# Adding the two halves of each attention head with a 0/1 matrix on TensorE

## The edit

The four folds become uses (`F`) of the `pj_ps` banks. For each head pair two float32 matmuls, each with a 128 by 128 window of a 0/1 matrix as weights and `o_acc` as the moving side, put the sums of the halves of both heads into one bank. ScalarE makes the squares and `ma_hi` from the bank, VectorE makes `ma_lo` from it, and the bank is free when `ma_lo` is done. The tiles `a_f` and `turned_half` go. The first weight loads of the next stage wait for the last fold in place of the last addition. Parts of the diff that only declare tiles and semaphores are left out.

```diff
@@ -131,6 +131,9 @@
     finished = len(finish_at)
+    for j, p in finish_at.items():
+        s, at, work = steps[len(steps) - len(tail) + j]
+        steps[len(steps) - len(tail) + j] = (s, at, work + [("F", p)])
@@ -141,7 +144,7 @@
-    uses += [("SSA",)] + [("WA", b) for b in range(kc)]
+    uses += [("F", n_q - 1), ("SSA",)] + [("WA", b) for b in range(kc)]
@@ -322,7 +324,7 @@
-            return {"R": rstd_ready, "Q": qst_done, ...
+            return {"F": ma_lo_done, "R": rstd_ready, "Q": qst_done, ...
@@ -560,7 +562,7 @@
-                sp.wait_ge(a_done, n_q)
+                sp.wait_ge(pj_ready, use_of[("F", n_q - 1)] + 1)
                 sp.wait_ge(weight_done, n_units)
@@ -710,20 +712,11 @@
                     act.wait_ge(pj_ready, use_of[("WP", b)] + 1)
                     act.activation(mixp[:, b, :], bank_at[use_of[("WP", b)]][:, 0:own], ACT.Copy).then_inc(mixp_done, 1)
 
-                def turn_half(p):
-
-                    act.wait_ge(o_added, last_value[n_sub - 1] - (n_q - 1 - p) + 1)
-                    act.wait_ge(o_added, halo_values[-1] + 1)
-                    if p >= 2:
-                        act.wait_ge(a_done, p - 1)
-                    for e in range(2):
-                        last = act.activation(turned_half[rows_of(e), p % 2, :], o_acc[rows_of(1 - e), 2 * p + e, :], ACT.Copy)
-                    last.then_inc(half_turned, 1)
-
                 def high_heads(p):
-                    act.wait_ge(a_done, p + 1)
-                    act.activation(ma_hi[:, p, :], a_f[:, p, :], ACT.Copy, scale=column(col_attn + p)).then_inc(ma_hi_done, 1)
-                    act.activation(sqa[:, p, :], a_f[:, p, :], ACT.Square).then_inc(a_sq, 1)
+                    bank = bank_at[use_of[("F", p)]][:, 0:own]
+                    act.wait_ge(pj_ready, use_of[("F", p)] + 1)
+                    act.activation(sqa[:, p, :], bank, ACT.Square).then_inc(a_sq, 1)
+                    act.activation(ma_hi[:, p, :], bank, ACT.Copy, scale=column(col_attn + p)).then_inc(ma_hi_done, 1)
 
@@ -804,14 +797,11 @@
-                    if s == n_sub and j in finish_at:
-                        turn_half(finish_at[j])
                     if s == n_sub and j - 1 in finish_at:
                         high_heads(finish_at[j - 1])
...
-                turn_half(n_q - 1)
                 high_heads(n_q - 1)
@@ -1079,15 +1069,9 @@
                     dve.tensor_tensor(wo_lo[i % O_RING][:, :, :], wo_f[i % O_RING][:, :, :], as_f32(wo_hi[i % O_RING][:, :, :]),
                                       ALU.subtract).then_inc(wo_lo_done, 1)
 
-                def join_half(p):
-                    dve.wait_ge(half_turned, p + 1)
-                    for e in range(2):
-                        last = dve.tensor_tensor(a_f[rows_of(e), p, :], o_acc[rows_of(e), 2 * p + e, :], turned_half[rows_of(e), p % 2, :], ALU.add)
-                    last.then_inc(a_done, 1)
-
                 def low_heads(p):
                     dve.wait_ge(ma_hi_done, p + 1)
-                    dve.scalar_tensor_tensor(out=ma_lo[:, p, :], in0=a_f[:, p, :], scalar=column(col_attn + p), in1=as_f32(ma_hi[:, p, :]),
+                    dve.scalar_tensor_tensor(out=ma_lo[:, p, :], in0=bank_at[use_of[("F", p)]][:, 0:own], scalar=column(col_attn + p), in1=as_f32(ma_hi[:, p, :]),
                                              op0=ALU.mult, op1=ALU.subtract).then_inc(ma_lo_done, 1)
 
@@ -1108,12 +1092,16 @@
+                dve.memset(fold[:, 0:HEAD_DIM], 0.0)
+                dve.memset(fold[:, P:P + HEAD_DIM], 0.0)
...
+                for half in range(2):
+                    dve.tensor_copy(fold[rows_of(half), HEAD_DIM:P], ident[rows_of(half), half * HEAD_DIM:(half + 1) * HEAD_DIM]).then_inc(fold_set, 1)
@@ -1194,13 +1182,10 @@
-                    if s == n_sub and j in finish_at:
-                        join_half(finish_at[j])
                     if s == n_sub and j - 1 in finish_at:
                         low_heads(finish_at[j - 1])
...
-                join_half(n_q - 1)
                 low_heads(n_q - 1)
@@ -1528,6 +1513,17 @@
                     if end == part_kc:
                         m.then_inc(pj_ready, 1)
 
+                def fold_heads(p):
+
+                    use = use_of[("F", p)]
+                    bank = start_use(use)[:, 0:own]
+                    pe.wait_ge(fold_set, 2)
+                    pe.wait_ge(o_added, last_value[n_sub - 1] - (n_q - 1 - p) + 1)
+                    pe.wait_ge(o_added, halo_values[-1] + 1)
+                    for e in range(2):
+                        m = pe.matmul(bank, fold[:, (1 - e) * HEAD_DIM:(1 - e) * HEAD_DIM + P], o_acc[:, 2 * p + e, :], start=(e == 0), stop=(e == 1))
+                    m.then_inc(pj_ready, 1)
+
                 def out_block(part, b, first=0, end=part_kc):
 
                     use = use_of[(("WP", "WA")[part], b)]
@@ -1643,6 +1639,8 @@
                             pool_group(item[1])
                         elif item[0] == "SSP":
                             sum_squares(use_of[item], sq4, group_sq)
+                        elif item[0] == "F":
+                            fold_heads(item[1])
                         elif item[0] == "WP":
                             out_block(0, item[1])
 
@@ -1658,6 +1656,7 @@
                 sum_squares(use_of[("SSA",)], sqa, a_sq, 0, part_kc - 2)
                 for b in range(2):
                     out_block(1, b, 0, part_kc - 1)
+                fold_heads(n_q - 1)
                 sum_squares(use_of[("SSA",)], sqa, a_sq, part_kc - 2, part_kc)
                 for b in range(kc):
                     out_block(1, b, part_kc - 1 if b < 2 else 0)
```

More of the change, by code:

```diff
@@ L178, in build @@
         ones = n.sb("ones", [P, P])
+        fold = n.sb("fold", [P, P + HEAD_DIM])
         eps = n.sb("eps", [P, 1])
@@ L240, in build @@
                 ma_hi, ma_lo = t_.sb("ma_hi", [P, n_q, own], F32R), t_.sb("ma_lo", [P, n_q, own], F32R)
-                a_f = t_.sb("a_f", [P, n_q, own])
-                turned_half = t_.sb("turned_half", [P, 2, own])
         with ExitStack() as ffn:
@@ L289, in build @@
         wo_in, wo_hi_done, wo_lo_done = n.sems("wo_in", O_RING), n.sem("wo_hi_done"), n.sem("wo_lo_done")
-        half_turned, a_done, a_sq, ma_hi_done, ma_lo_done = (n.sem(x) for x in ("half_turned", "a_done", "a_sq", "ma_hi_done", "ma_lo_done"))
+        fold_set, a_sq, ma_hi_done, ma_lo_done = (n.sem(x) for x in ("fold_set", "a_sq", "ma_hi_done", "ma_lo_done"))
         own_in, mix_scaled, mix_done, mix_last_done, mix_folded, mix_sq, ssm_done, mix_root, rm_done = (
@@ L324, in free_of @@
                 return attn_root, 1
-            return {"R": rstd_ready, "Q": qst_done, "U": u_done, "G": mp_lo_done, "WP": mixp_done, "WA": mix_scaled}[kind], i + 1
+            return {"F": ma_lo_done, "R": rstd_ready, "Q": qst_done, "U": u_done, "G": mp_lo_done, "WP": mixp_done, "WA": mix_scaled}[kind], i + 1
         def x_part(i):
```

## What the kernel has to compute

```python
merged = jnp.concatenate([
    rms_normalize(pool_out) * pool_scale,
    rms_normalize(attn_out) * attn_scale], axis=-1)
mix = merged @ w_out
x = x + rmsnorm(mix, norm_mix_post)
...
f = (jax.nn.silu(gate) * val) @ w_down
x = x + rmsnorm(f, norm_ffn_post)
```

## The kernel as it stood

| | |
|---|---|
| median of 3 runs | 609.49 us (607.16, 609.49, 621.98) |
| the profiled execution, its time | 610.94 us |
| its span, slowest core (core 3) | 609.1 us (cores: 600.1 to 609.1) |
| TensorE busy | 559.5 us (92%) |
| VectorE busy | 451.3 us (74%) |
| ScalarE busy | 369.1 us (61%) |
| GpSimd busy | 227.1 us (37%) |
| stretch 352 to 360 us: TensorE / VectorE busy, granted clock | 7.17 / 7.71 of 8.00 us, 0.76 |
| stretch 360 to 370 us | 9.02 / 8.91 of 10.00 us, 1.00 |
| stretch 370 to 380 us | 8.82 / 8.75 of 10.00 us, 1.00 |

### Its profile

The page is one execution under the profiler, slowest core; times in us unless marked ns, Lnnn a source line. Parts: engine busy times, 40 slices in busy tenths (PEclk is TensorE's granted clock), DMA queues, the critical chain, the costliest instruction groups (busy, mean ns, idle before and its releaser), DMA issues.

```text
span 609.1 us, 10775 instructions; the slowest of 8 cores (600.1 to 609.1 us)
## 1 busy us (share of the span) xinstructions
PE 559.5 (92%) x3900; PEld 522.9 (86%) x3900; DVE 451.3 (74%) x730; ACT 369.1 (61%) x685; POOL 227.1 (37%) x334
## 2 busy tenths in 40 slices
PE   4999699999999999999979798768799999999996
PEld 3888698999989999898978687667799999988885
DVE  3578777777877787776888998899888877773444
ACT  5687577556774676844555666544767656663343
POOL 3005524454253443633326744561245334240000
PEclk9999799999999999999999989969799999999999
DMA  8952331003210132110151112826775655553611
GB/s 223 282 169 68 105 104 53 19 18 121 70 53 19 34 106 70 56 53 0 54 151 60 49 41 86 271 76 171 247 209 179 192 180 175 189 190 104 201 41 69
DMA packets 30323, 69.43 MB, mean 114 GB/s; under 512 B 2752, under 2 KB 13248, under 8 KB 30272
## 3 DMA queue, kind: packets, MB, share of 16 engines
q1 hardware_dynamic: 30272, 68.76, 36.4%
HBM read 67.70 MB, written 1.05 MB: 113 GB/s over the span
## 4 chain that ended last, share of the span: by engine, by line
PE 31%; DVE 12%; ACT 3%; issue 2%; DMA 2%; POOL 1%; DVEq 0%; SPq 0%; ACTq 0%; POOLq 0%
PE pj_ps L1724 5%; PE z_ps L1724 5%; PE pj_ps L1443 3%; PE pj_ps L1445 2%; PE pj_ps L1444 2%; PE o_ps L1443 2%; PE o_ps L1445 2%; PE o_ps L1444 2%; PE wT_ps L1443 2%; PE wT_ps L1445 2%; PE wT_ps L1444 2%; DVE stick L1015 1%; DVE wo_lo L1079 1%; DMA wu_f<-in_w_u 1%; DVE mix L1230 1%
## 5 line engine op out<-in xcount | busy, mean ns | idle before, releaser
L1339 POOL TENSOR_TENSOR weight<-beta,stick 128x512 f32<-128x512 f32 (+2 forms) x71 | 75.2, 1058 | 169.3 <-issue 108.6
L1015 DVE TENSOR_TENSOR_SCAN stick<-z_ps,carry,beta 128x256 f32<-128x256 f32 (+1 forms) x128 | 86.7, 718 | 5.2 <-ACT z_ps L679 4.1
L1443 PE MATMUL pj_ps<-x_hi,wk_hi 128*128 128x256 f32 x224 | 66.2, 296 | 4.4 <-DVE v_both L957 4.4
L1444 PE MATMUL pj_ps<-x_lo,wk_hi 128*128 128x256 f32 x224 | 64.4, 287 | 0.0
L1445 PE MATMUL pj_ps<-x_hi,wk_lo 128*128 128x256 f32 x224 | 64.4, 287 | 0.0
L1427 POOL TENSOR_TENSOR f_f<-conv,conv 128x256 f32<-128x256 f32 x22 | 31.3, 1424 | 87.8 <-ACT conv L890 59.4
L1443 PE MATMUL pj_ps<-wv_hi,x_hi 128*128 128x512 f32 x128 | 52.3, 409 | 8.3 <-DVE wv_lo L913 8.3
L693 ACT ACTIVATE wT<-wT_ps 128x512 fp32r<-128x512 f32 (+1 forms) x64 | 37.4, 585 | 35.5 <-PE wT_ps L1591 34.6
L1028 DVE TENSOR_TENSOR wT<-wT_ps,wT 128x512 fp32r<-128x512 f32 (+1 forms) x64 | 42.9, 670 | 13.9 <-ACT wT L693 12.8
L1322 POOL TENSOR_TENSOR x_lo<-x_f,x_hi 128x512 fp32r<-128x512 f32 (+2 forms) x30 | 35.7, 1189 | 40.8 <-ACT x_hi L615 40.8
L1445 PE MATMUL pj_ps<-wv_hi,x_lo 128*128 128x512 f32 x128 | 50.7, 396 | 0.0
(11 more groups left out here) (300 smaller groups left out, 1876.0 us busy)
## 6 DMA issues: line engine op xcount, KB each, us to landing
up_f<-in_w_up SPq DMA_DIRECT2D x32, 512.0 KB, 4.1
xn<-in_x_rows SPq DMA_DIRECT2D x14, 512.0 KB, 3.4
x_f<-in_xT SPq DMA_DIRECT2D x24, 256.0 KB, 2.5
mix<-in_w_up SPq DMA_DIRECT2D x12, 512.0 KB, 4.6
up_f<-in_w_down SPq DMA_DIRECT2D x12, 512.0 KB, 3.6
wo_f<-in_w_out SPq DMA_DIRECT2D x16, 256.0 KB, 2.7
mix<-in_w_down SPq DMA_DIRECT2D x8, 512.0 KB, 3.5
w_st<-in_w_v SPq DMA_DIRECT2D x8, 256.0 KB, 7.6
```

The source lines that it names most:

```text
L1015: last = dve.tensor_tensor_scan(stick[u % 2][rows, e, SUB - w:SUB][:, ::-1], rest[:, ::-1], beta[u % 2][rows, e, 0:w], start, ALU.mult, AL ...
L1339: pool.tensor_tensor(unit_view(weight[u % 2], u, 0, w), unit_view(beta[u % 2], u, 0, w), unit_view(stick[u % 2], u, SUB - w + 1, w), ALU.m ...
L1443: pe.matmul(bank, w_hi, m_hi, start=first, stop=False)
L1444: pe.matmul(bank, w_hi, m_lo, start=False, stop=False)
```

## On the chip

The edit cost 0.90% of the run time.

The kernel became slower. The ratio of its time to the kernel before is 1.0090, with a 95% interval from 1.0059 to 1.0121: of 608.3 us that is 5.5 us more (3.6 to 7.4). The median of its eight executions is 623.47 us; half of them ran while the cores of one die or both were granted less clock, and the undisturbed ones lie between 614.31 and 616.80 us, against 607.16 to 610.55 us for the undisturbed ones before; the ratio compares these alone.

A forecast was written before the change was run, and what follows sets the result against it. In the last steps of attention VectorE, ScalarE and TensorE work in turns, along a chain of waits. Folds of 3.2 us and stalls of about 3 us, less 2.5 us, add 3.7 us to 608.3: 612 us, range 606.5 to 617.

The forecast's parts named there:

- the stall: Third block of the pooled projection: TensorE waits nearly 3 us for the bank until VectorE has written ma_lo of pair 0.
- the sum: Whole kernel: 3.2 us of folds and about 3 us of stalls, less some 2.5 us, gives 3.7 us more.
- the credit: Last steps of attention, VectorE: of 4.0 us of half additions that go, some 2.5 us really shortens the chain of waits.
- The last fold: End of attention: it stands behind the first attended blocks, so ma_lo of pair 3 comes no sooner after pair 2's; unpriced.
- The folds: TensorE, last steps of attention: eight float32 matmuls of two 380 ns passes, about 0.8 us a fold, four 3.2 us.
- The rival: VectorE, lighter, delivers each ma_lo early, TensorE's stalls vanish, 2 us of the chain are won: 606.5 us; no separate chance.

## Looking back

### Why the prediction was right in direction and wrong in size

The main cause of the slowdown is the bank that a fold holds. The next-but-one pooled block needs it, and TensorE stood idle for 2.88 us until VectorE had written ma_lo at the end of its step; on six of eight cores the granted clock then was 0.50 to 0.67 over the next 4.3 us. With the folds in idle banks the ratio fell from 1.0090 to 1.0026, and with the two waits alone put into the old kernel, without any fold, it rose to 1.0105.

**The direction and the stall.** 3.7 us more were forecast, from 608.3 to 612 us within 606.5 to 617, and 5.5 us (3.6 to 7.4) more were measured. That the third pooled block would wait nearly 3 us for ma_lo of pair 0 was right: 2.88 us, 2.91 at most. The scores of the last unit did queue behind it. That the sum came within 1.8 us is in part luck: its 3.2 us for the folds and its credit of 2.5 us, neither of which showed at that size, nearly cancel, and two costs were missing.

**The range.** The median of all eight executions, 623.47 us, lies above it; the four lowest, 614.31 to 616.80 us, lie in its upper part. The forecast started from the two lower of three times before and left out the third, 621.98 us, and an upper end of 617 us has no room for such executions: four of eight took 620.68 to 622.42 us before, and four took 630.15 to 667.74 us after.

**What failed: the credit.** The sum took 2.5 us off for half additions that leave the chain of waits. Little came off in the kernel as changed: the stretch from the last pooled split to the reciprocal behind the projection rose by 5.4 us, from 41.07 to 46.48, and inside it only two parts became shorter on every core, by 0.2 us (from ma_lo of pair 1 to that of pair 2) and by 0.3 us (from ma_lo of pair 3 to the next reciprocal). The additions had stood on the chain while TensorE's wait did not exist; with it the chain moved to VectorE's scan, addition to `o_acc`, weight split and ma_lo, which the change leaves as they are, and VectorE's relief became idle time: 4.72 us ahead of its next transposed block. The credit is there once the bank is free: from ma_lo of pair 1 to that of pair 2 it took 7.3 us on every core before, 7.2 us with the change and 6.5 us on every core with the folds in idle banks, and from pair 0 to pair 1 a median of 7.62, 11.22 and 6.81 us.

**What was missing: the clock.** The sum had no term for the work behind the stall. Two cores kept 2.4 GHz and needed 9.99 us for that stretch, the six others 10.84 to 12.02 us: 0.85 to 2.0 us more. With the folds in idle banks TensorE had no wait there, and all eight cores kept 2.4 GHz through it.

**The last fold.** That it stands behind the first attended blocks was seen, and it was said that ma_lo of pair 3 comes "no sooner" after that of pair 2. That delay was priced at nothing, and ma_lo of pair 3 came 2.1 us later, 4.88 us behind in place of 2.75. With the last fold moved ahead of those blocks and the folds in idle banks, it took 2.60 us, and the ratio went from 1.0026 to 0.9977. With the move alone the ratio was 1.0078, which cannot be told from the 1.0090 of the change.

**The folds.** A fold was priced at about 0.8 us of TensorE by the float32 sum of squares, and that held: two passes of 379 ns for each matmul, 0.7 to 0.9 us from its start to the next work at the full clock and 1.4 us at the lower one. Counting all four as time lost did not hold: the kernel with the folds in idle banks and the last one moved ahead runs all of them and takes 0.9977 of the time before. On balance what they add on TensorE is made good by the copies and additions that go. It is not so on every core: where the first fold met the lower clock, on three cores of the changed kernel, the stretch around it took 9.11 to 9.20 us, against at most 7.99 before.

**The rival.** VectorE, lighter by its additions, was to deliver each ma_lo early enough for the stalls to vanish, at 606.5 us. It could not, since ma_lo is held back by its place behind the scan and the weight split, not by the additions: ma_hi was ready at 359.76 us and ma_lo began at 361.70.

Three things stay open. One is how the split between stall and clock would fall on other executions. Another is why the place of the last fold is worth 3.0 us by the ratio where the stretch from the last pooled split to the reciprocal behind the projection differs by 0.8 us (40.60 and 39.78); the first compares whole executions by their slowest core, eleven and ten of them, the second the medians of one execution each. The last is why the kernel with the folds in idle banks is still 0.26% slower than before, about 1.6 us, although that stretch is 0.5 us shorter in it; its slowest core is one of two whose first fold met the lower clock, but that this is the rest is not shown.

### What to carry to other kernels

Moving an operation to an engine that writes into a rotating buffer also moves the buffer's release: ask who reads it last, where that reader's instruction stands in its engine's order, and who needs the buffer next. An operation that is cheap in its own time can cost more than its own time in the wait behind it: here a fold of about 0.8 us made TensorE wait 2.88 us, and an idle buffer elsewhere removed the wait, and the stage was then shorter than before. An operation on an in-order engine is as late as the work issued ahead of it, as the last fold was behind 18 matmuls; so the one that the end waits for goes first.

### What the runs showed of the hardware

The same idle time led to different clocks. After a wait of 2.88 us on TensorE, cores 2 and 4 went on at a granted clock of 1.00 and core 1 at 0.60 over the next 4.3 us; core 3, after 2.91 us, had 0.50 over 3.3 us. In the 1.6 us ahead of the wait the clock was 1.00 on all eight. A wait on TensorE can therefore cost up to 2.0 us more than its length in this kernel, and the eight cores of one execution do not pay it alike. With the folds in idle banks there was no wait, the granted clock was 1.00 on all eight cores from ma_lo of pair 0 to that of pair 1, and this stretch was the same to 0.02 us on all of them. A fold's four records took 1.03 us at the full clock and 1.92 us at the lower one.
